# Gate products between the turns of an attention loop: pieces of twice the size, in the turns that compute no scores

## The chip, the core and the metric

The kernel runs on one core of a Trainium2 chip. A core has a matrix engine (TensorE, PE in the rows; its weight loads are listed apart as PEld), a vector engine (VectorE, DVE), an engine for activation functions (ScalarE, ACT), GpSimdE (POOL) and SyncE (SP), which here only issues weight transfers. Each engine runs its own instructions in the order of the program and waits on semaphores that the others raise. The metric is the device time of one execution, in microseconds (us).

## The reference

Two blocks of two layers each, on 256 tokens of width 1024. The change lies in the first block. Its layers do, cut to what matters:

```
h = modulate(rms_norm(x), ...)                       # 256 latent tokens, and 256 context tokens
gate_logits, mq, mk, mv, nq, nk, nv = mixer_proj(h)  # gate_logits: 2048 wide, h @ w_in[:, :2048]
y_mla = softmax(mq mk^T) mv                          # latent queries on context and latent keys
y_na  = softmax(nq nk^T + bias) nv                   # the same, with a bias that also masks a window
(layer 0 also: y_mla_c, y_na_c, context queries on context keys)
g = sigmoid(gate_logits)
y = g[:, :1024] * (y_mla @ w_mla_o) + g[:, 1024:] * (y_na @ w_na_o)
x = x + gt1 * (y @ w_out);  x = x + gt2 * squared_relu_mlp(...)
```

The first 1024 columns of the gate logits do not depend on the attention. The kernel computes them, as eight tiles of 128 columns ("g1"), while the attention runs.

## The kernel before

**Products.** Weights and activations are split into a high and a low part, and a product over one slice of 128 of the inner dimension is three matmuls (`split_product`, L562, L563, L564). A tile of the gate takes eight slices, so 24 matmuls; each has 512 columns in layer 0 (latent and context tokens) and 256 in layer 1.

**Attention.** `softmax_attention` walks over tiles of 128 queries of one head. Layer 0 has 64 tiles in four groups of 16 (mla, mlac, nac, na), layer 1 has 32 (mla, na). Turn i of TensorE's loop issues, in this order: the scores (L898); the transposes of the probabilities of tile i-3 (L714); the value products of tile i-4, where there are any (L906); and last `fill(i)`, which here is `gate_step`. In the groups nac and na the scores of two tiles are issued together in the even turn, and the odd turn has none (`rows_apart`). An even turn and the odd one behind it are called a pair below.

**Values.** Four tiles share one unit of value products, done in two halves: the first half in the turn with (i-4) % 4 == 3, the second with (i-4) % 4 == 1. Both are odd turns, so the pairs with a first half and with a second half alternate. All units write the same single PSUM bank:

```
TURN_BANKS, VALUE_BANKS, GATE_BANKS = (0, 1, 2, 3, 4), (5,), (6, 7)
ps = next_bank(tiles[j][0], "Y", u // 4, until=("y_copied", tiles[j][0], u // 4), among=VALUE_BANKS)
```

so the first half of a unit waits until VectorE has copied the unit before it out of the bank (`y_out`, L2286), and until ScalarE has copied the transposed probabilities to SBUF (L1364).

**The other engines.** Per tile VectorE does, in this order: in the group na the addition of the bias to the scores (L1884), the maximum (L1885), then for the tile before it the reciprocal and the scaling of the probabilities (L1889, L1891), then `y_out` if a unit is due, then copies of h_lo or a half of the split of a gate weight (L1928). The copy of a unit falls on the turn of an even tile, behind the maximum of that tile, whose scores TensorE issues in the very pair that holds the next first half. ScalarE does, per tile, the copy of transposed probabilities (L1364), the exponential (L1370), and at some turns a half of a weight split (L1415) or the exponential of a finished gate tile (L1598).

**The gate's turns.** `FILL_FROM, FILL_STEPS = (34, 18), (4, 2)`: tile n of the gate takes the turns from 34 + 4n in layer 0 and from 18 + 2n in layer 1, both even numbers, that is 34 to 65 and 18 to 33. Its PSUM bank is one of banks 6 and 7 in turn; ScalarE frees it with the exponential.

Of the kernel before, what the change touches and what calls it, by code (L numbers as in the profile page):

```python
# [41 lines left out]
KT = D // P  # L42
# [14 lines left out]
FILL_FROM, FILL_STEPS = (34, 18), (4, 2)  # L57
# [201 lines left out]
def program(nc, dram, numbers):  # L259
# [3 lines left out]
    with ctx:  # L263
# [19 lines left out]
        def event(name, *key):  # L283

            assert not numbers or (name, *key) in numbers, (name, *key)
            return sem(name), numbers.get((name, *key), 1)
# [150 lines left out]
        at = 2048 + 8 * T  # L437
# [93 lines left out]
        def _(pe):  # L531
            used = {"chunk": -1, "open": set()}

            def next_bank(*key, until, among=None):

                return take(pe, "bank", key, until, among)
# [11 lines left out]
            def split_weights(key):  # L548

                i, off, nk, w = place[key]  # L550
                if i != used["chunk"]:
                    used["chunk"] = i
                    pe.wait_ge(*event("w_lo", i))
                used["open"].add(i)
                if slots[i][0] == 3:
                    both = small_hi[:, slots[i][3], :], small_lo[:, slots[i][1], :]
                else:
                    both = [w_parts[slots[i][3]][:, a, :] for a in range(2)]
                return [v[:, off:off + nk * w].rearrange("p (k w) -> p k w", k=nk) for v in both]

            def split_product(ps, w, k, hi, lo, nk):
                pe.matmul(ps, w[0][:, k, :], hi, start=k == 0, stop=False)  # L562
                pe.matmul(ps, w[0][:, k, :], lo, start=False, stop=False)  # L563
                return pe.matmul(ps, w[1][:, k, :], hi, start=False, stop=k == nk - 1)  # L564
# [12 lines left out]
            def full(ins, *key, more=False):  # L577

                ins.then_inc(*signal("psum_full", *key))
                for i in used["open"]:  # L580
                    seen[("chunk_used", i)] = ("psum_full", *key)
                if not more:
                    used["open"] = set()
# [200 lines left out]
            for l in range(L):  # L784
# [138 lines left out]
                def gate_step(i):  # L923

                    n, step = divmod(i - FILL_FROM[l], FILL_STEPS[l])
                    if not 0 <= n < KT:
                        return
                    if step == 0:
                        gate_bank[0] = next_bank("g1", l, n, until=("gate_exp", "g1", l, n), among=GATE_BANKS)
                    w = split_weights(("g1", l, n))  # L930
                    at = KT // FILL_STEPS[l]
                    for k in range(at * step, at * step + at):
                        if n == 0:
                            pe.wait_ge(*event("h_lo", "h", l, k))
                        mm = split_product(gate_bank[0][:, 0:cw], w, k, gate_hi[:, k, :], h_lo[:, k, :], KT)
                    if step == FILL_STEPS[l] - 1:
                        full(mm, "g1", l, n)

                softmax_attention([t for g in groups(l) for t in head_tiles(*g[0:7])], 4, between=last_queries, fill=gate_step)
                for n in range(KT):  # L940
                    turn_tile("g2", n, gate_hi, h_lo, "gate_exp")
# [62 lines left out]
            for lw in range(L):  # L1004
                l = L + lw
# [1822 lines left out]
```

## Time and profile before

| | us |
|---|---|
| median of 3 runs (lowest, highest) | 2030.67 (2028.97, 2031.76) |
| the profiled execution | 2029.56 |
| its span, from the first to the last instruction | 2027.6 |
| TensorE busy in the span | 1920.4 (95%) |
| VectorE busy | 1366.2 (67%) |
| ScalarE busy | 922.3 (45%) |

The profiled execution took 1.96 us more than its span and 1.11 us less than the median. TensorE is busy in almost every slice of the span; the other two have idle time throughout. In the span the attention with gate products runs from 308.4 to 399.8 us in layer 0 and from 1083.3 to 1141.4 us in layer 1.

### The profile page before, as it was taken

The page shows a single profiled execution, that of the slowest core. Times are in us where ns is not written, and L with a number is a line of the kernel's source. Part 1 is how long each engine was busy: PE and PEld are TensorE (multiplying, and loading weights), DVE is VectorE, ACT ScalarE, POOL GpSimd, SP SyncE. Part 2 cuts the span into 40 slices and gives each one's busy share as a digit, 9 for nine tenths or more (in the row PEclk, how much of TensorE's full clock was granted, in tenths as well). Part 3 has the DMA queues.
Part 4 walks back from the last instruction along what each step waited for, and adds up shares of the span by engine and source line. Part 5 has one row for each costly group of instructions (what it writes and reads, how often), then busy time and mean ns, then how long its engine had stood idle before and what let it go on. Part 6 is the DMA issues. An engine that isn't in the chain of part 4 may idle for free.

```text
span 2027.6 us, 29595 instructions
## 1 busy us (share of the span) xinstructions
PE 1920.4 (95%) x11518; PEld 1608.0 (79%) x11518; DVE 1366.2 (67%) x2448; ACT 922.3 (45%) x1623; POOL 27.8 (1%) x56
## 2 busy tenths in 40 slices
PE   7999999999999999999999998999999989999987
PEld 3776456688888888887756888999999879999877
DVE  6665466688788888765557666566776755776764
ACT  3345365554432232345546655444444543444552
POOL 0000000000000000000000000000000000000000
PEclk9999989999999999999989999999999999999998
DMA  7331301155265555323141345544454325454323
GB/s 282 122 122 43 117 26 42 63 176 166 104 218 191 184 206 191 142 94 102 37 156 43 120 151 192 177 170 175 151 163 142 108 84 167 156 160 143 105 76 102
DMA packets 56473, 272.18 MB, mean 134 GB/s; under 512 B 6416, under 2 KB 7568, under 8 KB 39184
## 3 DMA queue, kind: packets, MB, share of 16 engines
q1 hardware_dynamic: 48848, 225.40, 32.6%
q0 software_dynamic: 7488, 44.90, 6.3%
q8 instruction: 93, 1.52, 0.3%
q14 instruction: 44, 0.36, 0.1%
HBM read 269.22 MB, written 1.05 MB: 133 GB/s over the span
## 4 chain that ended last, share of the span: by engine, by line
PE 72%; DVE 13%; ACT 8%; issue 5%; DMA 1%; SPq 0%; ACTq 0%; DVEq 0%
PE bank L562 17%; PE bank L563 17%; PE bank L564 17%; PE bank L898 3%; ACT w_parts L1401 3%; DVE small_lo L1915 2%; PE bank L906 2%; PE bank L714 2%; PE bank L598 1%; PE bank L1179 1%; PE bank L1180 1%; PE bank L1181 1%; PE bank L995 1%; PE bank L609 1%; ACT small_hi L1399 1%
## 5 line engine op out<-in xcount | busy, mean ns | idle before, releaser
L562 PE MATMUL bank<-h_hi,small_hi 128*128 128x256 f32 (+3 forms) x992 | 312.5, 315 | 12.3 <-DVE small_lo L1915 6.2
L563 PE MATMUL bank<-h_lo,small_hi 128*128 128x256 f32 (+3 forms) x992 | 302.1, 305 | 0.0
L564 PE MATMUL bank<-h_hi,small_lo 128*128 128x256 f32 (+3 forms) x992 | 302.1, 305 | 0.0
L1915 DVE TENSOR_TENSOR small_lo<-ring,small_hi 128x1024 fp32r<-128x1024 f32 (+2 forms) x196 | 227.1, 1171 | 104.3 <-ACT small_hi L1399 102.5
L563 PE MATMUL bank<-h_parts,w_parts 128*128 128x256 f32 (+1 forms) x784 | 263.1, 336 | 0.0
L1918 DVE TENSOR_TENSOR w_parts<-ring,w_parts 128x2048 fp32r<-128x2048 f32 x87 | 199.3, 2291 | 90.1 <-ACT w_parts L1401 90.0
L1401 ACT ACTIVATE w_parts<-ring 128x2048 fp32r<-128x2048 f32 x86 | 164.0, 1907 | 174.3 <-PE bank L564 174.3
L562 PE MATMUL bank<-b_parts,w_parts 128*128 128x256 f32 (+1 forms) x656 | 218.9, 334 | 1.5 <-DVE w_parts L1918 1.1
L563 PE MATMUL bank<-b_parts,w_parts 128*128 128x256 f32 (+1 forms) x656 | 218.1, 332 | 0.0
L564 PE MATMUL bank<-b_parts,w_parts 128*128 128x256 f32 (+1 forms) x656 | 217.9, 332 | 0.0
L562 PEld LDWEIGHTS bank<-h_hi,small_hi 128*128 128x128 f32 (+2 forms) x992 | 188.1, 190 | 26.8 <-issue 13.9
L1399 ACT ACTIVATE small_hi<-ring 128x1024 fp32r<-128x1024 f32 (+2 forms) x196 | 193.6, 1006 | 6.8 <-DMA ring<-in_w 6.7
L563 PEld LDWEIGHTS bank<-h_lo,small_hi 128*128 128x128 f32 (+2 forms) x992 | 188.2, 190 | 10.6 <-issue 2.2
L564 PEld LDWEIGHTS bank<-h_hi,small_lo 128*128 128x128 f32 (+2 forms) x992 | 187.9, 189 | 8.8
L562 PE MATMUL bank<-h_parts,w_parts 128*128 128x256 f32 (+1 forms) x528 | 178.4, 338 | 9.8 <-DVE w_parts L1918 4.2
L564 PE MATMUL bank<-h_parts,w_parts 128*128 128x256 f32 (+1 forms) x528 | 176.1, 334 | 0.0
L563 PEld LDWEIGHTS bank<-h_parts,w_parts 128*128 128x128 f32 x784 | 150.4, 192 | 13.4
L562 PEld LDWEIGHTS bank<-b_parts,w_parts 128*128 128x128 f32 x656 | 124.8, 190 | 15.3 <-issue 3.1
L564 PEld LDWEIGHTS bank<-b_parts,w_parts 128*128 128x128 f32 x656 | 124.7, 190 | 11.9
L563 PEld LDWEIGHTS bank<-b_parts,w_parts 128*128 128x128 f32 x656 | 124.7, 190 | 11.7
L562 PEld LDWEIGHTS bank<-h_parts,w_parts 128*128 128x128 f32 x528 | 101.2, 192 | 22.0 <-issue 9.4
L1971 DVE SCALAR_TENSOR_TENSOR prob<-lowrank,c_rows 128x1024 f32<-128x1024 f32 x96 | 113.3, 1217 | 0.0
(297 smaller groups left out, 3850.5 us busy)
## 6 DMA issues: line engine op xcount, KB each, us to landing
ring<-in_w SPq DMA_DIRECT2D x204, 512.0 KB, 3.5
ring<-in_w SPq DMA_DIRECT2D x96, 1024.0 KB, 4.9
lowrank<-in_rows POOLq DMA_DIRECT2D x24, 1024.0 KB, 5.2
prob<-in_rows POOLq DMA_DIRECT2D x24, 512.0 KB, 3.8
wide<-in_ada SPq DMA_DIRECT2D x8, 1024.0 KB, 9.9
ring<-in_w SPq DMA_DIRECT2D x16, 288.0 KB, 2.9
lowrank<-in_bias POOLq DMA_DIRECT2D x2, 2048.0 KB, 10.0
x<-in_x SPq DMA_DIRECT2D x2, 1024.0 KB, 9.9
```

What stands on the lines that cost most here:

```text
L562: pe.matmul(ps, w[0][:, k, :], hi, start=k == 0, stop=False)
L563: pe.matmul(ps, w[0][:, k, :], lo, start=False, stop=False)
L564: return pe.matmul(ps, w[1][:, k, :], hi, start=False, stop=k == nk - 1)
L598: mm = pe.matmul(out, w[:, k, :], src(k), start=first and k == 0, stop=last and k == nk - 1)
L714: mm = pe.transpose(ps[:, P * k:P * k + P], given("prob", (g, u))[:, P * k:P * k + P], ident)
L898: return pe.matmul(ps[:, 0:P * nk], qs[r, a, q:q + P], ks[r, a, 0:P * nk], start=True, stop=True)
L906: mm = pe.matmul(ps[VD * a:VD * a + VD, 0:T], vs[:, k, v:v + VD], turned[:, a, k, :], start=k == 0, stop=k == nk - 1)
L1399: act.activation(small_hi[:, pair, 0:size], small[:, slot, 0:size], ACT.Copy).then_inc(*signal("w_hi", i))
L1401: act.activation(w_parts[pair][:, 0, 0:size], ring[:, slot, 0:size], ACT.Copy).then_inc(*signal("w_hi", i))
L1915: dve.tensor_tensor(small_lo[:, slot, 0:size], small[:, slot, 0:size], small_hi[:, pair, 0:size].bitcast(F32), ALU.subtract).then_inc(*sig ...
L1918: dve.tensor_tensor(w_parts[pair][:, 1, 0:size], ring[:, slot, 0:size], w_parts[pair][:, 0, 0:size].bitcast(F32), ALU.subtract).then_inc(* ...
L1971: ins = dve.scalar_tensor_tensor((product1 if l else product if b < 40 else product2)[:, s, :], w, 1.0, c_rows[:, s, :], ALU.mult, ALU.mul ...
```

## The change

Gate products are no longer issued in the even turns of a tile's share but only in the odd ones, and there twice as many: 12 instead of 6 matmuls in layer 0, 24 instead of 12 in layer 1. The bank is taken in the first odd turn. The number of products, the turn in which a tile of the gate is complete, and everything that the other engines do stay as they are; on VectorE, ScalarE, SyncE and GpSimdE the order of the instructions is the same before and after.

```diff
                 def gate_step(i):
 
                     n, step = divmod(i - FILL_FROM[l], FILL_STEPS[l])
-                    if not 0 <= n < KT:
+                    if not 0 <= n < KT or step % 2 == 0:
                         return
-                    if step == 0:
+                    if step == 1:
                         gate_bank[0] = next_bank("g1", l, n, until=("gate_exp", "g1", l, n), among=GATE_BANKS)
                     w = split_weights(("g1", l, n))
-                    at = KT // FILL_STEPS[l]
-                    for k in range(at * step, at * step + at):
+                    each = 2 * KT // FILL_STEPS[l]
+                    for k in range(each * (step // 2), each * (step // 2) + each):
                         if n == 0:
                             pe.wait_ge(*event("h_lo", "h", l, k))
                         mm = split_product(gate_bank[0][:, 0:cw], w, k, gate_hi[:, k, :], h_lo[:, k, :], KT)
```

TensorE, layer 0, turns 62 and 63, a pair with a first half, before, from the transposes of the even turn on. L714 are transposes, L562 to L564 gate products, L906 value products; the waits are on events named in the code.

```order
L714 MATMUL bank<-con,prob 128x128 [waits exp,probs]
L714 MATMUL bank<-con,prob 128x128 x3
L562 MATMUL bank<-h_hi_56,w_parts_50 128x512 [waits gate_exp]
L563 MATMUL bank<-h_parts,w_parts_50 128x512
L564 MATMUL bank<-h_hi_56,w_parts_50 128x512
L562 MATMUL bank<-h_hi_56,w_parts_50 128x512
L563 MATMUL bank<-h_parts,w_parts_50 128x512
L564 MATMUL bank<-h_hi_56,w_parts_50 128x512
L714 MATMUL bank<-con,prob 128x128 [waits probT,probs]
L714 MATMUL bank<-con,prob 128x128 x3
L906 MATMUL bank<-probT,wide 64x256 [waits v_copied,probT,y_copied]
L906 MATMUL bank<-probT,wide 64x256 x3
```

The same place of the changed kernel:

```order
L714 MATMUL bank<-con,prob 128x128 [waits exp,probs]
L714 MATMUL bank<-con,prob 128x128 x3
L714 MATMUL bank<-con,prob 128x128 [waits probT,probs]
L714 MATMUL bank<-con,prob 128x128 x3
L906 MATMUL bank<-probT,wide 64x256 [waits v_copied,probT,y_copied]
L906 MATMUL bank<-probT,wide 64x256 x3
L562 MATMUL bank<-h_hi_56,w_parts_50 128x512 [waits gate_exp]
L563 MATMUL bank<-h_parts,w_parts_50 128x512
L564 MATMUL bank<-h_hi_56,w_parts_50 128x512
L562 MATMUL bank<-h_hi_56,w_parts_50 128x512
L563 MATMUL bank<-h_parts,w_parts_50 128x512
L564 MATMUL bank<-h_hi_56,w_parts_50 128x512
```

The six products between the two groups of transposes stand behind the value products now, ahead of the six that were there already; the two groups of transposes and the value products follow each other directly.

TensorE, layer 1, turns 22 and 23, also a pair with a first half; the piece begins with the last three of the twelve products of the even turn.

```order
-L562 MATMUL bank<-h_hi_56,w_parts_50 128x256
-L563 MATMUL bank<-h_parts,w_parts_50 128x256
-L564 MATMUL bank<-h_hi_56,w_parts_50 128x256
 L714 MATMUL bank<-con,prob 128x128 [waits probT,probs]
 L714 MATMUL bank<-con,prob 128x128 x3
 L906 MATMUL bank<-probT,wide 64x256 [waits v_copied,probT,y_copied]
 L906 MATMUL bank<-probT,wide 64x256 x3
+L562 MATMUL bank<-h_hi_56,w_parts_50 128x256 [waits w_lo,gate_exp]
+L563 MATMUL bank<-h_parts,w_parts_50 128x256
+L564 MATMUL bank<-h_hi_56,w_parts_50 128x256
+L562 MATMUL bank<-h_hi_56,w_parts_50 128x256
+L563 MATMUL bank<-h_parts,w_parts_50 128x256
```

Here twelve products move from ahead of the odd turn's transposes and value products to behind them; the wait for the split weights (`w_lo`) moves with them.

## Rows read from the trace of the kernel before

**Rows 1.** busy time of each engine over the whole span (page, part 1)

```profile
PE 1920.4 (95%) x11518; PEld 1608.0 (79%) x11518; DVE 1366.2 (67%) x2448; ACT 922.3 (45%) x1623; POOL 27.8 (1%) x56
```

**Rows 2.** stretches: PE, PEld, DVE, ACT, POOL busy, PEclk, DMA share, GB/s

```profile
308.42:399.80 91.38, 89.56 (x469) 56.43 (x467) 54.65 (x140) 47.22 (x116) 1.04 (x2) 1.00 0.14 49
1083.34:1141.40 58.06, 54.56 (x390) 39.72 (x388) 37.02 (x87) 33.14 (x68) 0.00 (x0) 1.00 0.18 65
```

**Rows 3.** PE timeline, layer 0, turns 58, 59: start, us, line

```profile
374.62 0.66 PE L714 MATMUL bank<-con,prob 128*128 128x128 f32 x4
375.03 0.48 PE L562 MATMUL bank<-h_hi,w_parts 128*128 128x512 f32 x1
375.34 0.39 PE L563 MATMUL bank<-h_parts,w_parts 128*128 128x512 f32 x1
376.50 0.60 PE L714 MATMUL bank<-con,prob 128*128 128x128 f32 x4
377.03 1.08 PE L906 MATMUL bank<-probT,wide 128*64 128x256 f32 x8
```

**Rows 4.** timeline of PE, layer 1, turns 16 and 17, no products between

```profile
1084.40 1.09 PE L714 MATMUL bank<-con,prob 128*128 128x128 f32 x8
1085.42 1.08 PE L906 MATMUL bank<-probT,wide 128*64 128x256 f32 x8
```

**Rows 5.** timeline of PE: first-half value products, three of layer 0 and the last

```profile
313.79 0.65 PE L906 MATMUL bank<-probT,wide 128*64 128x256 f32 x4
332.91 0.65 PE L906 MATMUL bank<-probT,wide 128*64 128x256 f32 x4
364.86 1.08 PE L906 MATMUL bank<-probT,wide 128*64 128x256 f32 x8 [0.36 <-DVE sq L2286]
389.19 1.08 PE L906 MATMUL bank<-probT,wide 128*64 128x256 f32 x8
```

**Rows 6.** timeline of DVE, layer 0: the copies that empty the value bank

```profile
312.87 0.42 DVE L2286 COPY tmp<-bank 128x256 f32<-128x256 f32 x1
331.83 0.42 DVE L2286 COPY sq<-bank 128x256 f32<-128x256 f32 x1
364.39 0.42 DVE L2286 COPY sq<-bank 128x256 f32<-128x256 f32 x1
376.38 0.42 DVE L2286 COPY sq<-bank 128x256 f32<-128x256 f32 x1
388.71 0.42 DVE L2286 COPY sq<-bank 128x256 f32<-128x256 f32 x1
```

**Rows 7.** timeline of PE, layer 1: first and last first-half value products

```profile
1091.57 1.08 PE L906 MATMUL bank<-probT,wide 128*64 128x256 f32 x8
1130.57 1.08 PE L906 MATMUL bank<-probT,wide 128*64 128x256 f32 x8
```

**Rows 8.** timeline of DVE, layer 1: the copies before these two

```profile
1091.10 0.42 DVE L2286 COPY tmp<-bank 128x256 f32<-128x256 f32 x1
1129.97 0.42 DVE L2286 COPY sq<-bank 128x256 f32<-128x256 f32 x1
```

**Rows 9.** PE timeline, layer 1, turn 20: second product, next transpose

```profile
1095.88 0.28 PE L563 MATMUL bank<-h_parts,w_parts 128*128 128x256 f32 x1
1097.20 0.60 PE L714 MATMUL bank<-con,prob 128*128 128x128 f32 x4
```

**Rows 10.** timeline of PE: two waits, in turn 18 and after the attention

```profile
1089.14 0.63 PE L714 MATMUL bank<-con,prob 128*128 128x128 f32 x4 [1.43 <-ACT prob L1370]
1144.14 0.36 PE L562 MATMUL bank<-h_hi,w_parts 128*128 128x256 f32 x1 [2.81 <-DVE w_parts L1918]
```

**Rows 11.** stretches around these waits: us, PE busy (x), PEclk, DMA share, GB/s

```profile
1086.40:1089.80 3.40, 1.97 (x12) 1.00 0.00 0
1142.50:1145.90 3.40, 1.76 (x13) 0.94 0.23 60
1145.90:1149.30 3.40, 3.40 (x20) 0.56 0.62 253
```

## The prediction

> **What bounds the kernel now.** I read the page first: TensorE is busy for 95% of the span, VectorE for 67% [rows 1], so a change that only reorders TensorE's work counts where it makes TensorE wait or saves it a switch. The windows of the two stretches with gate products come next. In layer 0 TensorE is busy for 89.56 of 91.38 us, in layer 1 for 54.56 of 58.06 us, at a granted clock of 1.00, the upper level of 2.4 GHz, in both [rows 2]. So TensorE bounds both stretches, there is hardly a wait to remove, and what is left to ask is what the new order adds. For that I read the timelines of TensorE and VectorE, pair by pair.
>
> A pair of layer 0 without a wait shows the steps [rows 3]: transposes from 374.62, the first of six products at 375.03, the second at 375.34, the second transposes at 376.50, value products at 377.03, six more products behind them. The products do more than fill TensorE's queue. While they run, VectorE works through the pair's first tile (bias, maximum, scaling of the tile before) and then empties the single value bank: its copy starts at 376.38, takes 0.42 and ends at 376.80 [rows 6], 0.23 us ahead of the value products that need the bank.
>
> How close this is shows where the copy comes later. In turn 55 TensorE is marked as waiting 0.36 us for it: the copy starts at 364.39 and ends at 364.81, the value products start at 364.86 [rows 5, 6]. So they start 0.05 us after the copy's end. In layer 1 it is the same in turn 19: the copy ends at 1091.10 + 0.42 = 1091.52, the values start at 1091.57 [rows 7, 8].
>
> **The change, part by part.** *Pairs with a second half of a unit* (eight in layer 0, four in layer 1) have no such wait. They lose one switch and get another. Four transposes and the step to what follows took 375.03 - 374.62 = 0.41 and 377.03 - 376.50 = 0.53 us, 0.94 together; where eight stand in a row ahead of value products they take 1085.42 - 1084.40 = 1.02 us [rows 3, 4]. That is 0.08 lost. The first product behind transposes takes 0.31 us to the next one, the later ones (376.50 - 375.34) / 5 = 0.232 [rows 3]; one such first product less is 0.08 won. Sum: 0 per pair. In the groups with 256 keys there are half as many transposes, and I take 0 there too.
>
> The page "TensorE: Matmul & The Clock Gate" of the Trainium skill, section "Back-to-back issue gap", gives about 81 ns per pair of weight load and matmul in a sustained run at 128 columns. The eight transposes in a row here take 1.02 / 8 = 0.128 us each [rows 4], so the trace does not agree. By the page's figure eight would take an estimated 0.65 us, each of these twelve pairs would win about 0.37 us more, and the sum below would be smaller by some 4 us.
>
> *Pairs with a first half* (eight in layer 0, four in layer 1, the first in turns 34 and 18) are where the order hurts. The products of the even turn no longer stand ahead of the value products. These are ready to issue 1.02 us after the start of the first transposes: at 375.64 instead of 377.03 in the pair shown. But the copy of the value bank is not earlier. It hangs on the scores of this very pair, which TensorE issues where it did, and on VectorE's own order, which is unchanged. So TensorE waits from 375.64 to 376.85. The copy of the transposed probabilities is the other thing the values wait for; in the rows the value-bank copy is always the later one, and I price only that. Queued behind the waiting instruction are the remaining value products, all the products of the pair and then the scores of the next pair. VectorE and ScalarE wait for those scores, so the loop shifts as a whole; nothing runs ahead to fill the wait.
>
> The price of such a pair: the products that stood ahead now come behind, less what the value products can start earlier, which is the lead of the copy's end (plus 0.05) over the old start.
>
> - Layer 0: six products, 6 x 0.232 = 1.39 us. Leads: 313.79 - 312.87 - 0.42 - 0.05 = 0.45 in the first, 0.61 in the largest (332.91 and 331.83), 0 at 364.86, 0.18 at 377.03, 0 in the last (389.19 and 388.71) [rows 3, 5, 6]; the other three, read in the same way, are 0.39, 0.38 and 0. Sum of the eight 2.01. Price 8 x 1.39 - 2.01 = 9.1 us.
> - Layer 1: twelve products of (1097.20 - 1095.88) / 11 = 0.12 us [rows 9], 1.44 us. Leads: 0 in the first, 0.13 in the last (1130.57 - 1129.97 - 0.42 - 0.05) [rows 7, 8], and 0.14 and 0.13 in the two between. Price 4 x 1.44 - 0.40 = 5.4 us.
>
> Together 14.5 us. Bounds of this term: 0 if the values found the bank free whenever they come, and 8 x 1.39 + 4 x 1.44 = 16.9 us if no value product could start earlier than now. I take 14.5, since both times are read from rows for each of the twelve pairs.
>
> The wait for split weights that now stands in an even turn of layer 1 moves behind the value products, by which time the split is done. It is no separate term, because the price counts from the copy's end. ScalarE's exponential of a finished gate tile comes at the same turn as before, so the bank of the gate is free as it was.
>
> *The clock.* New waits can cost clock. In turn 18 TensorE already waits 1.43 us for transposes that start at 1089.14 [rows 10]. In the changed order these last to 1089.14 + 1.02 = 1090.16, and then comes the wait for the copy until 1091.57, 1.41 us. With only the transposes between them TensorE stands still for 2.84 us. One stretch of before has that: it waits 2.81 us up to 1144.14 [rows 10], and the clock that was granted then falls from 1.00 to a mean of 0.56 over 3.4 us, close to the lower level of 1.2 GHz [rows 11]. At 0.56, 0.44 x 3.4 = 1.5 us of work are lost. The single wait of 1.43 us left the clock at 1.00 [rows 11]. The other new waits are single, the longest in turn 55, which waits 0.36 us already [rows 5] and loses the 1.39 us of six products ahead of it: 1.75 us; nothing of before shows whether one like it costs clock. Bounds: 0, and 1.5 us for each of the twelve, 18 us. I take one fall, 1.5 us, since only one place comes near to the row that has one.
>
> Sum: 14.5 + 1.5 = 16.0 us on top of the profiled execution's 2029.56, so 2045.6; that execution is 1.1 us under the median of the runs, against which the forecast is **2046.7 us**.
>
> **Rivals.** *Many falls of the clock.* If the single waits of 1.2 to 1.8 us also bring the clock down, say in five more pairs, 7.5 us come on top: 2054. For it: no row of before has a wait of 1.75 us beside a clock that stays up. Against it: the wait of 1.43 us, which left the clock alone [rows 11].
>
> *The wait is given back.* If the shifted stages behind the attention find their own inputs ready where TensorE now waits, part returns. Behind layer 1 there is the wait of 2.81 us [rows 10]; but it hangs on VectorE's split, which follows the last copy of the value bank and so shifts along. For half of the 14.5 returned: 2039.
>
> *No change.* If the copy did not hold the values, because VectorE got to it earlier, nothing would be added and the pairs would come out even: 2030.7. Against it stands that the values start 0.05 us behind the copy both at 364.86 and at 1091.57.
>
> *Faster.* The mechanism is fewer switches: in each of the 24 pairs the first product behind transposes goes, 24 x 0.08 = 1.9 us, if the transposes in a row cost no more than apart and the values find the bank free. The point that decides is whether the copy ends before the values can start: in the pair shown, by 375.64. It would give 2028.8. Against it: the copy ends at 376.80, and the eight transposes take 0.08 more.
>
> **How the numbers follow.** About 0.2% (4 us) is what a measurement of this kernel can tell from no change. Forecast, with no more than two or three falls of the clock: 0.68, from 2043 to 2050. Many falls: 0.14. Given back in part: 0.08. No change: 0.05. Faster: 0.05, of which a part would stay within 0.2%. So slower 0.91, the same 0.06, faster 0.03. The range from 2041 to 2053 leaves out most of the cases below and the upper part of the many falls, about 0.2.
>
> **What would show it.** Right: in the profile of the changed kernel the first-half value products (L906) carry a wait named after the copy of L2286, of 0.5 to 1.8 us, in twelve pairs, and start 0.05 us behind its end; pairs with a second half keep their length; the two stretches are longer by about 9 and 5 us, more where the clock falls; TensorE's busy time hardly changes at an equal clock; what follows has the same length. Wrong: value products without a wait, a copy that ends earlier relative to the pair's scores, or stretches that grow while the whole does not. If the second-half pairs grow or shrink by more than 0.1 us, the account of the switches is wrong.

## The result and the profile after

The changed kernel takes 2048.69 us in the median of 4 runs (2045.98 to 2049.24), the kernel before 2029.82 (2027.37 to 2031.76, 4 runs). The ratio is 1.0091, with a 95% interval from 1.0079 to 1.0104: slower, by 18.9 us between the medians. The forecast was 2046.7 us with a range from 2041 to 2053.

The profiled execution took 2048.62 us with a span of 2046.7. TensorE's busy time hardly grew [rows 1]:

```profile
PE 1924.7 (94%) x11518; PEld 1612.3 (79%) x11518; DVE 1366.3 (67%) x2448; ACT 921.3 (45%) x1623; POOL 27.8 (1%) x56
```

That is 4.3 us more busy time in 19.1 us more span; the rest is waiting. Where it lies shows the view of waits of the changed kernel (engine, line, who is waited for: us in total, times, longest), first over the gate's turns of layer 0; the two rows are the same copy, told apart by the buffer that it writes to:

```profile
PE bank L906 <- DVE sq L2286: 7.3, 6, 1.8
PE bank L906 <- DVE tmp L2286: 1.8, 2, 1.0
```

then over those of layer 1:

```profile
PE bank L906 <- DVE sq L2286: 3.4, 2, 1.7
PE bank L906 <- DVE tmp L2286: 3.1, 2, 1.7
```

Eight waits of together 9.1 us and four of together 6.5: 15.6 us for the copy of the value bank, in place of the 0.36 us that the kernel before lost in turn 55 [rows 5].

The windows from the value products of turn 33 (in layer 1 the transposes of turns 16 and 17) to those of the last unit hold all gate products of a layer. Columns: length, busy time of PE, PEld, DVE, ACT and POOL, PEclk, DMA share, GB/s. Before:

```profile
309.64:397.90 88.26, 86.44 (x444) 54.45 (x443) 54.02 (x138) 46.75 (x114) 0.42 (x1) 1.00 0.13 49
1084.40:1139.39 54.99, 51.56 (x370) 38.19 (x369) 36.87 (x85) 32.56 (x66) 0.00 (x0) 1.00 0.17 61
```

and after:

```profile
306.86:403.94 97.08, 86.46 (x444) 55.18 (x443) 54.05 (x138) 46.05 (x114) 0.42 (x1) 1.00 0.13 44
1089.36:1152.76 63.40, 54.19 (x371) 40.72 (x369) 36.89 (x85) 32.11 (x66) 0.00 (x0) 0.95 0.15 52
```

Layer 0 grows by 8.82 us, layer 1 by 8.41, together 17.2. In layer 0 the granted clock is 1.00 as before and PE is busy for the same time, so all of it is waiting. In layer 1 the clock is 0.95, PE is busy for 2.6 us more with the same matmuls, and idle for 5.8 us more.

The pair that [rows 3, 6] show, turns 58 and 59, in the changed kernel; first TensorE, from this pair's scores on:

```profile
377.08 1.13 PE L898 MATMUL bank<-wide 64*128 64x512 f32 x4
378.14 1.09 PE L714 MATMUL bank<-con,prob 128*128 128x128 f32 x8
380.38 1.08 PE L906 MATMUL bank<-probT,wide 128*64 128x256 f32 x8 [1.15 <-DVE sq L2286]
384.34 1.13 PE L898 MATMUL bank<-wide 64*128 64x512 f32 x4
390.38 1.13 PE L898 MATMUL bank<-wide 64*128 64x512 f32 x4
```

then the copy on VectorE:

```profile
379.90 0.42 DVE L2286 COPY sq<-bank 128x256 f32<-128x256 f32 x1
```

The eight transposes follow each other from 378.14, the values could start at 378.14 + 1.02 = 379.16, the copy ends at 380.32, the values start at 380.38. That is 1.22 us late; the profile, which counts from the modelled end of the transposes, marks 1.15 of it as waiting. From the start of the pair's scores to the end of the copy it is 380.32 - 377.08 = 3.24 us, as before (scores at 373.56, copy until 376.80 [rows 6]):

```profile
373.56 1.13 PE L898 MATMUL bank<-wide 64*128 64x512 f32 x4
```

The next pair, from the scores at 384.34 to those at 390.38, has a second half and no wait, and takes 6.04 us.

### The profile page after: what moved, and what is told of

Same layout as the page of the kernel before. It is cut to its first block, busy times and chain, and to the rows that moved or that the text cites. A ratio compares the mean times of both kernels' runs of the same rounds, so it can differ in the third digit from the quotient of the medians.

```text
span 2046.7 us, 29595 instructions
## 1 busy us (share of the span) xinstructions
PE 1924.7 (94%) x11518; PEld 1612.3 (79%) x11518; DVE 1366.3 (67%) x2448; ACT 921.3 (45%) x1623; POOL 27.8 (1%) x56
## 4 chain that ended last, share of the span: by engine, by line
PE 70%; DVE 14%; ACT 9%; issue 5%; DMA 2%; SPq 0%; ACTq 0%; DVEq 0%
PE bank L562 17%; PE bank L564 16%; PE bank L563 16%; PE bank L898 3%; ACT w_parts L1401 3%; DVE small_lo L1915 2%; PE bank L906 2%; PE bank L598 1%; PE bank L1179 1%; DMA wide<-in_ada 1%; PE bank L1181 1%; PE bank L1180 1%; PE bank L995 1%; PE bank L714 1%; PE bank L609 1%
## 5 line engine op out<-in xcount | busy, mean ns | idle before, releaser
L562 PE MATMUL bank<-h_hi,small_hi 128*128 128x256 f32 (+3 forms) x992 | 312.9, 315 | 12.3 <-DVE small_lo L1915 6.2
L564 PE MATMUL bank<-h_hi,small_lo 128*128 128x256 f32 (+3 forms) x992 | 302.8, 305 | 0.0
L562 PE MATMUL bank<-b_parts,w_parts 128*128 128x256 f32 (+1 forms) x656 | 219.0, 334 | 1.5 <-DVE w_parts L1918 1.1
L564 PE MATMUL bank<-b_parts,w_parts 128*128 128x256 f32 (+1 forms) x656 | 217.9, 332 | 0.0
L562 PEld LDWEIGHTS bank<-h_hi,small_hi 128*128 128x128 f32 (+2 forms) x992 | 188.8, 190 | 26.9 <-issue 13.9
L564 PEld LDWEIGHTS bank<-h_hi,small_lo 128*128 128x128 f32 (+2 forms) x992 | 188.5, 190 | 8.7
L562 PE MATMUL bank<-h_parts,w_parts 128*128 128x256 f32 (+1 forms) x528 | 177.7, 337 | 9.8 <-DVE w_parts L1918 4.2
L564 PE MATMUL bank<-h_parts,w_parts 128*128 128x256 f32 (+1 forms) x528 | 175.5, 332 | 0.0
L562 PEld LDWEIGHTS bank<-b_parts,w_parts 128*128 128x128 f32 x656 | 124.8, 190 | 15.2 <-issue 3.1
L564 PEld LDWEIGHTS bank<-b_parts,w_parts 128*128 128x128 f32 x656 | 124.7, 190 | 11.9
L562 PEld LDWEIGHTS bank<-h_parts,w_parts 128*128 128x128 f32 x528 | 100.8, 191 | 21.8 <-issue 9.4
```

## The experiments

Each was timed in five rounds against the kernel before on the same chip. "Layer 0" and "layer 1" below are the two windows described above; 88.26 and 54.99 us before, 97.08 and 63.40 us in the changed kernel. The windows are read from one profiled execution of each kernel, the ratios from all its runs. An added line in a kernel moves the lines behind it by one.

**Early copy with the changed order.** VectorE copies a unit out of the value bank one turn earlier, in the odd turn that finished it, for all units from the gate's first turn on (not shown: the copy of the last unit behind the loop goes, as it is taken inside it):

```diff
-                    if per == 4 and j >= 4 and j % 4 == 0:
+                    early = per == 4 and i - 9 >= 0 and (i - 9) % 4 == 0 and i >= FILL_FROM[tiles[0][0][1]] - 1
+                    if early:
+                        y_out(tiles[i - 9][0], tiles[i - 9][1] // 4)
+                    if per == 4 and j >= 4 and j % 4 == 0 and i <= FILL_FROM[tiles[0][0][1]] - 1:
                         y_out(tiles[j - 4][0], tiles[j - 4][1] // 4)
```

> The changed order, and VectorE empties the value bank one turn earlier (in the odd turn that finished it, not behind the maximum of the next pair's first tile). My theory: the added time is the wait for this copy, so the waits after L2286 go from all twelve first-half value products. What is left is the wait for ScalarE's copy of the transposed probabilities: values start 1.33 us after the first transposes (as after the last tile in both layers) where 1.02 would be free, 0.31 us in twelve pairs, less 0.4 us for the wait of turn 55 that was there before, less 0.1 us in three pairs of layer 1: about 2 us over before, ratio 1.000 to 1.003. Rival, the length comes from the longer runs of products or from the transposes in a row: the waits go and the time stays near 1.009. Rival, the values wait for the transposed probabilities in the first place: waits of the same size under another name, 1.007 to 1.009.

Measured: 2033.06 us against 2031.00, ratio 1.0010 (1.0001 to 1.0020). The waits for the copy (here L2287) are gone from the gate's turns, and with them nearly the whole loss, though the runs of 12 and 24 products and the eight transposes in a row are still there. The windows:

```profile
308.69:398.81 90.12, 86.47 (x443) 55.58 (x443) 54.15 (x138) 45.98 (x114) 0.42 (x1) 1.00 0.13 48
1083.22:1138.41 55.19, 51.21 (x370) 38.53 (x369) 36.90 (x85) 32.04 (x66) 0.00 (x0) 1.00 0.17 60
```

Layer 0 is 1.86 us longer than before, layer 1 0.20, the clock 1.00 in both. What is left is the second thing that the values wait for. TensorE in turns 58 and 59:

```profile
374.88 1.09 PE L714 MATMUL bank<-con,prob 128*128 128x128 f32 x8
376.27 1.08 PE L906 MATMUL bank<-probT,wide 128*64 128x256 f32 x8 [0.30 <-issue]
```

and ScalarE's copy of the transposed probabilities:

```profile
375.57 0.60 ACT L1364 ACTIVATE probT<-bank 128x512 f32<-128x512 f32 x1 [2.94 <-PE bank L714]
```

It ends at 376.17, 0.10 us ahead of the values; they start 1.39 us after the start of the transposes where 1.02 would be free. The trace files this wait of 0.30 us under "issue", so the name of the releaser is read from the times here; in the first pair of layer 0 a wait of the same size stands under the copy's name:

```profile
311.82 0.65 PE L906 MATMUL bank<-probT,wide 128*64 128x256 f32 x4 [0.30 <-ACT probT L1364]
```

Nothing of it was visible in the changed kernel, because the value bank was always the later one. Both rivals are out.

**Early copy with the order of before.** The same edit on the kernel before.

> The order of before, with VectorE emptying the value bank one turn earlier. My theory: in the order of before the products of the even turn cover this copy but for turn 55, so the earlier copy gives 0.4 us there and nothing else: ratio 0.999 to 1.001. Rival, the copy in its old place also delays the chain of scores and exponentials that the transposes of layer 1 wait for: some 2 us less, 0.999 or under.

Measured: 2031.20 us, ratio 0.9997 (0.9988 to 1.0006). No difference that can be told, as the products of the even turn cover the copy in its old place. The windows:

```profile
309.54:397.32 87.78, 86.32 (x443) 54.44 (x443) 54.63 (x138) 46.72 (x114) 0.42 (x1) 1.00 0.14 49
1084.01:1140.01 56.00, 51.55 (x371) 38.18 (x369) 36.89 (x85) 32.31 (x66) 0.00 (x0) 1.00 0.17 59
```

Layer 0 is shorter by 0.48 us, of which 0.36 is the wait of turn 55. Layer 1 is longer by 1.01, which I had not expected: the copy now stands ahead of the second half of the weight split on VectorE, and in three pairs the products wait longer for this split. The wait in the kernel before (us in total, times, longest):

```profile
PE bank L562 <- DVE w_parts L1928: 0.7, 3, 0.2
```

and with the early copy, where the line has moved by one:

```profile
PE bank L562 <- DVE w_parts L1929: 1.7, 3, 0.6
```

**Double pieces in one layer only.** The conditions of the change are tied to one layer, here layer 0; the other run has `l == 1`:

```diff
-                    if not 0 <= n < KT or step % 2 == 0:
+                    if not 0 <= n < KT or (l == 0 and step % 2 == 0):
```

(Not shown: the turn in which the bank is taken and the size of a piece are tied to the layer in the same way.)

> Pieces of double size in layer 0 only. My theory: the eight first-half pairs of layer 0 alone, 9.1 us, and no fall of the clock in this stretch: ratio 1.004 to 1.005. Rival, most of the change's time is layer 1 with its falls of the clock: 1.002 or under.

> Pieces of double size in layer 1 only. My theory: four first-half pairs, 5.4 us, and 1.5 us for each fall of the clock that the new waits bring, of which the profile of the changed kernel has two in this stretch: 7 to 9 us, ratio 1.0035 to 1.0045. Rival, the falls there are chance and not the waits': 5.4 us, 1.0027, with a granted clock of 1.00 through the stretch.

Measured: layer 0 only 2041.31 us, ratio 1.0047 (1.0034 to 1.0059); layer 1 only 2039.38 us, ratio 1.0039 (1.0026 to 1.0052). Their sum, 0.86%, is the change's 0.91% within the intervals. Layer 0 only:

```profile
308.85:407.61 98.76, 88.13 (x443) 56.07 (x443) 54.06 (x138) 46.09 (x114) 0.42 (x1) 0.98 0.12 43
1093.49:1148.48 54.99, 51.53 (x370) 38.16 (x369) 36.90 (x85) 32.59 (x66) 0.00 (x0) 1.00 0.18 60
```

layer 1 only:

```profile
306.57:394.94 88.37, 86.53 (x444) 54.50 (x443) 54.03 (x138) 46.81 (x114) 0.43 (x1) 1.00 0.13 49
1083.29:1148.00 64.71, 55.48 (x371) 41.86 (x369) 36.90 (x85) 32.14 (x66) 0.00 (x0) 0.92 0.15 52
```

The layer that was left alone has its length of before: layer 1 54.99 us, layer 0 88.37 against 88.26. The changed one differs from the changed kernel's by the clock. Layer 0 is 98.76 here against 97.08, at a clock of 0.98 against 1.00; layer 1 is 64.71 against 63.40, at 0.92 against 0.95. My expectation had no fall of the clock in layer 0: this execution had one, so that part was wrong. It came behind the longest of the twelve waits, that of turn 55, here 1.77 us up to 369.11. The fall (length, busy time and count of TensorE, PEclk, DMA share, GB/s):

```profile
369.20:372.60 3.40, 3.40 (x13) 0.55 0.36 99
```

**The changed kernel again, unaltered.**

> The changed kernel a second time, unaltered, for its spread and its clock. My theory: the twelve waits for L2286 are the same to 0.1 us, 17 us in all; falls of the clock in the two stretches differ from execution to execution, between one and four, 1.5 us each, so that the stretches differ by that and nothing else. Rival, the falls have fixed places: again two, in turns 22 and 26 of layer 1.

Measured: 2047.61 us, ratio 1.0092 (1.0078 to 1.0106). (The 17 us of the expectation counted four shorter waits for L2286 ahead of the gate's turns, which the kernel before has too; in the twelve pairs it is 15.6 us here as well.) The windows:

```profile
308.87:405.99 97.12, 86.50 (x443) 55.15 (x443) 54.05 (x138) 46.04 (x114) 0.42 (x1) 1.00 0.13 44
1092.85:1157.54 64.69, 55.47 (x371) 41.84 (x369) 36.90 (x85) 32.12 (x66) 0.00 (x0) 0.92 0.15 51
```

Layer 0 agrees with the first profile to 0.04 us. Layer 1 is 1.29 us longer, at a clock of 0.92 against 0.95. It again has two falls, but elsewhere, so they have no fixed places. One is in turns 18 and 19, where the prediction had put its one fall: the clock goes down while the values wait, stays down for 6.80 us, twice as long as the falls of the first profile, and the eight value products take 1.97 us where they took 1.08. The other (0.54 from 1147.50 to 1150.90) is behind the last of the four waits of layer 1. The value products of turn 19 and the first fall:

```profile
1100.03 1.97 PE L906 MATMUL bank<-probT,wide 128*64 128x256 f32 x8 [1.37 <-DVE tmp L2286]
1099.40:1106.20 6.80, 6.17 (x28) 0.50 0.01 4
```

The run with double pieces in layer 1 only has its falls behind the same two waits as this one, the first again of 6.80 us (0.51 from 1089.90 to 1096.70).

**Double pieces ahead of the values.** One step in the loop of the changed kernel is exchanged, so that in a turn the gate products come first:

```diff
-                    if i > AHEAD:
-                        values_behind(i - AHEAD - 1)
                     if fill:
                         fill(i)
+                    if i > AHEAD:
+                        values_behind(i - AHEAD - 1)
```

> The changed order with one difference: in a turn the gate products come ahead of the value products, not behind them. My theory: what costs is that the value products reach the single bank before it is empty, not that the pieces are doubled; here 12 or 24 products (2.9 us) stand ahead of the values, more than before, so no wait for L2286 is left and the clock stays up in both stretches. The pairs lose switches as well: scores 1.06, eight transposes up to the first product about 0.92, products 0.31 + 11 x 0.232, values up to the next scores 1.02, together 5.9 us against 6.09 before, so 3 to 6 us under before over 24 pairs: ratio 0.997 to 0.999. Rival, doubled pieces delay the scores and with them the exponentials whatever the place: over 1.002.

**Single pieces ahead of the values.** The same exchange on the kernel before.

> The pieces of before (in every turn, single size), with the gate products ahead of the value products in the turn. My theory: values are covered as well, and the pair is as short as with double pieces ahead (1.06 + two groups of transposes of 0.41 each + two pieces of 1.47 + values 1.02, 5.85 us): ratio 0.997 to 0.999, the same as double_ahead within what can be told. Rival, the size of the pieces matters: this one stays at 1.000 while double_ahead is under it, or the other way round.

Measured: double pieces ahead 2026.32 us against 2029.69 before, ratio 0.9984 (0.9976 to 0.9993); single pieces ahead 2027.74, ratio 0.9987 (0.9978 to 0.9997). Both intervals lie under 1, so both are faster than before, but by less than the 0.2% that the prediction took as the least that can be told; they can't be told apart from each other. Double pieces ahead:

```profile
308.73:393.65 84.92, 83.16 (x443) 54.60 (x443) 54.06 (x138) 45.99 (x114) 0.41 (x1) 1.00 0.14 51
1078.35:1131.43 53.08, 49.73 (x370) 38.05 (x369) 36.89 (x85) 32.04 (x66) 0.00 (x0) 1.00 0.18 63
```

single pieces ahead:

```profile
308.97:394.17 85.20, 83.50 (x443) 53.86 (x443) 54.05 (x138) 46.55 (x114) 0.41 (x1) 1.00 0.14 50
1081.39:1135.76 54.37, 50.36 (x370) 38.05 (x369) 36.90 (x85) 32.54 (x66) 0.00 (x0) 1.00 0.17 61
```

In these profiles the stretches with double pieces are 3.34 and 1.91 us shorter than before, those with single ones 3.06 and 0.62. A pair of layer 0 with double pieces ahead:

```profile
370.75 1.09 PE L714 MATMUL bank<-con,prob 128*128 128x128 f32 x8
371.60 0.48 PE L562 MATMUL bank<-h_hi,w_parts 128*128 128x512 f32 x1
376.60 1.09 PE L714 MATMUL bank<-con,prob 128*128 128x128 f32 x8
```

From transposes to transposes it is 376.60 - 370.75 = 5.85 us, where a pair takes 6.08 us from scores to scores before (379.64 to 385.72, shown below), and there is no wait. The step from eight transposes to a product is 0.85 us, where the step to value products cost 1.02 [rows 4]. So the order with products ahead of the values beats both kernels, by a little.

## Why the prediction was right

*The wait for the value bank* was the main term, 14.5 us. It is there by name in twelve pairs, 15.6 us in all against the 0.36 us of before, and goes when the copy comes earlier (double_early_copy) or when products stand ahead of the values again (double_ahead). The part of layer 0, 9.1 us, came out as 8.82 and 8.86 us in the two profiles of the changed kernel, both at a clock of 1.00. The part of layer 1, 5.4 us, has to be parted from the clock. With the early copy the same order runs at a clock of 1.00, and TensorE is busy there for 51.21 us; in the changed kernel it is busy for 54.19, so 2.98 of the 8.41 us are the clock's and 5.43 are left. The longest wait was forecast as 1.75 us, in turn 55. Here are that pair and the first pairs of layer 1 in the changed kernel:

```profile
367.06 1.08 PE L906 MATMUL bank<-probT,wide 128*64 128x256 f32 x8 [1.76 <-DVE sq L2286]
1094.11 1.06 PE L714 MATMUL bank<-con,prob 128*128 128x128 f32 x8 [1.44 <-ACT prob L1370]
1096.54 1.08 PE L906 MATMUL bank<-probT,wide 128*64 128x256 f32 x8 [1.36 <-DVE tmp L2286]
1100.60 1.13 PE L898 MATMUL bank<-wide 64*128 64x512 f32 x4
1106.76 1.13 PE L898 MATMUL bank<-wide 64*128 64x512 f32 x4
1108.08 1.06 PE L714 MATMUL bank<-con,prob 128*128 128x128 f32 x8 [0.20 <-ACT prob L1370]
1110.84 1.63 PE L906 MATMUL bank<-probT,wide 128*64 128x256 f32 x8 [1.70 <-DVE tmp L2286]
```

It is 1.76. In turn 18 the old wait of 1.44 us for the transposes and the new one of 1.36 follow each other, as worked out from [rows 10]. The size of the single-pair terms could be read so closely because neither end of the wait moved: from the pair's scores to the end of the copy it is 3.24 us before and after, in the pair shown.

*The switches*, put at 0: the scores at both ends of a pair with a second half are, before, in layer 0 and layer 1,

```profile
379.64 1.13 PE L898 MATMUL bank<-wide 64*128 64x512 f32 x4
385.72 1.13 PE L898 MATMUL bank<-wide 64*128 64x512 f32 x4
1094.21 1.13 PE L898 MATMUL bank<-wide 64*128 64x512 f32 x4
1100.36 1.13 PE L898 MATMUL bank<-wide 64*128 64x512 f32 x4
```

so 6.08 and 6.15 us. In the changed kernel such pairs take 6.04 us in layer 0 (from 384.34, above) and 1106.76 - 1100.60 = 6.16 in layer 1. That holds. The eight transposes in a row took 1.02 us up to the values where these did not wait (373.12 - 372.10 in turns 56 and 57 of the changed kernel), as [rows 4] had it.

*The clock* was the term that was mis-sized. I took one fall, 1.5 us, in turn 18. The changed kernel's profile has two, and neither is there. Stretches of TensorE alone (length, busy time and count, PEclk, DMA share, GB/s), each time the stretch ahead of a fall and the fall, and last turn 18:

```profile
1107.60:1111.00 3.40, 1.50 (x12) 1.00 0.32 72
1111.06:1114.47 3.41, 3.41 (x17) 0.53 0.52 219
1124.70:1128.10 3.40, 1.71 (x14) 1.00 0.73 234
1128.13:1131.54 3.41, 3.41 (x19) 0.53 0.18 74
1093.10:1096.50 3.40, 1.06 (x8) 1.00 0.00 0
1096.50:1099.90 3.40, 3.36 (x27) 1.00 0.03 7
```

Before the first fall TensorE was busy for 1.50 us in 3.40, ahead of the second for 1.71; the clock that was granted then is near the lower level of 1.2 GHz, 0.53 as the mean of these windows. In turn 18 it was busy for only 1.06 us, and the clock stayed at 1.00. In the two other executions with these waits in layer 1 (the second profile and the run with layer 1 only) turn 18 did bring a fall, of twice the length. So the place was a good guess. Two steps of this term were wrong: that only the longest standstill brings a fall, and that a fall lasts for 3.4 us only. Single waits of 1.7 us, with the transposes and 0.2 us of waiting ahead of them, brought one fall or two in each of the three executions; which wait does in a given execution is open.

What a fall costs was read well where it is as long as the one it was read from: the two of the first profile cost 2.98 us, 1.5 each. In the two others TensorE is busy for 55.47 and 55.48 us against the 51.21 at a clock of 1.00, so the falls cost 4.3 us, against the 1.5 of the forecast. The granted clock says much the same: one minus the clock, times the window, is 0.05 x 63.40 = 3.2 us and 0.08 x 64.7 = 5.2 us (two digits of a clock leave 0.3 us open, and a part of the slow time falls into waits). Layer 0 at 0.98 should lose 2.0 us and is 1.68 longer than at 1.00 (98.76 against 97.08). In all stretches without these waits (before, both early copies, both versions with products ahead, the layer left alone) the granted clock is 1.00. In layer 1 all three executions with the waits have falls, and none of the six without them: there it is shown that the waits bring them. In layer 0 one execution of three has a fall, which shows less.

*What lies outside the stretches.* They account for 17.2 of the 19.1 us between the two profiled spans. The other 1.9 are spread: up to turn 33 the changed kernel's execution is 2.78 us shorter (306.86 against 309.64), between the layers 1.08 shorter (685.42 against 686.50), behind layer 1 5.73 longer (893.94 against 888.21), with the same instructions. The second profile of the changed kernel has the same span of 2046.7 us, and there the part behind layer 1 is 2046.7 - 1157.54 = 889.2 us, 1.0 longer than before. So the 5.73 us are not the change's; what makes these parts differ between executions is open. The forecast reached the measured time with 14.5 us for the wait, which measured 14.3 (8.82 and 5.43), and 1.5 for the clock, which measured 3.0 and 4.3. That it came within 2 us of the median is owed to the wait, whose size was read; the clock was taken at half of what it cost or less, and the range had room for it.

*The rivals.* "Faster" would have needed the copy to end before the values could start; "no change" that it did not hold them. Both fall with the twelve waits. "Given back" falls with the length behind the stretches, which did not shrink; the wait of 2.81 us behind layer 1 is 2.81 us in the changed kernel too. "Many falls" was the nearest: the two profiles of the changed kernel lost 3.0 and 4.3 us to the clock, not the 1.5 of the forecast nor the 9 of this rival.

## What to carry to other kernels

Work that fills the gaps of a dependent loop is not only throughput: where it stands decides what it covers. Before moving it, list for each instruction that would move up what it waits for and when that is ready, counted from an event that does not move; the price is the moved work less the slack. Here, with the fill ahead of the waiting instruction instead of behind it, the size of its pieces made no difference that could be told.

## What the runs showed of the hardware

Two things I had not expected. Waits of 1.4 to 1.7 us that come back every 14 to 16 us in layer 1 cost TensorE's clock 3.0 to 4.3 us in 63 to 65 us, in places that differ between executions of the same program; waits of 0.7 to 1.8 us every 10 to 14 us in layer 0 cost nothing in two executions and 1.7 us in a third. And eight transposes in a row took 0.17 us less up to a gate product (0.85, form 128*128 in the rows) than up to value products (1.02, form 128*64). What makes that difference was not tried.
